# Gathering tokens for two experts at a time: the one-hot matrix becomes the stationary operand, and the gathered rows are turned afterwards

## The chip, the core and the metric

The kernel runs on one core of one Trainium2 chip. The metric is the device time in microseconds of one execution. TensorE (PE in the profile) multiplies, VectorE (DVE) and ScalarE (ACT) compute elementwise, and the queue of SyncE (SPq) issues most DMAs. PSUM has eight banks, here `bank0` to `bank7`, each of 128 partitions by 512 fp32 numbers.

## What is computed

One decoder layer for 256 prompt tokens and 8 sample tokens, all in fp32: a mixer (mLSTM and SSD heads), and behind it a mixture of 16 SwiGLU experts, of which each token uses two. The change lies in the mixture, which the reference writes in dense form:

```python
def per_row(args):
    xr, gr = args
    hg = jnp.einsum('sd,edf->sef', xr, p['w_gate'])
    hu = jnp.einsum('sd,edf->sef', xr, p['w_up'])
    return jnp.einsum('sef,efd->sd', jax.nn.silu(hg) * hu * gr[..., None], p['w_down'])
```

Here `xr` is the normalised token row (1024 numbers), `gr` its 16 gates, all but two of them zero, and each of the three matrices of an expert is 1024 by 1024 in fp32, 4 MiB.

## The kernel before

The mixer ends with the router. Then a loop over rounds runs; with these inputs every expert has at most 64 tokens (`CAP = 64` places), so there is one round. In it the sixteen experts follow one another, `x_` from 0 to 15, in four groups `q` of four, `e` being the number within the group.

**Gather.** `PX[token, place]` is a one-hot matrix: 1 where a token sits at a place of an expert. VectorE writes it by comparing ranks with a ramp (`places`, line 1543): first the places of group 0, later those of the other three groups. `xn` holds the normalised tokens, in three tiles of 128, 128 and 8 rows (`TOK`). `gather(q)` (line 2079) takes a 128x128 piece of `xn` as the stationary operand and streams 256 columns of `PX` past it (four experts of 64 places), for each of eight pieces of the model dimension and three token tiles: 24 matmuls into banks 0, 1, 6 and 7 (`GBANK`). The result is already feature by place, which is the form that the projections want. `gathered(q)` copies it to `XG` and multiplies it by the norm's gain, which is a number per partition there: four pieces by VectorE (line 1571), four by ScalarE (line 1071). It stands in front of expert 0 and in the last expert of groups 0, 1 and 2.

**Expert.** `project` (line 2107) multiplies `XG` with half a gate or up matrix: eight pairs of matmuls, of 64 stationary columns each, side by side in the array. ScalarE takes silu (line 1077), VectorE multiplies (line 1590), `hidden_rows` (line 2118) turns the product by four transposes, and line 2169 multiplies with the down matrix. Every second expert `scatter` (line 2129) adds the weighted rows back to the tokens `h_tok`, with VectorE at line 1581. In the order of TensorE the gate projection of the next expert stands in front of `hidden_rows` of this one, and its up projection behind this one's down product.

**Weights.** They come in halves of 2 MiB into six slots of `ring`. SyncE issues each half at line 604 (`half_matrix`), once a semaphore tells that TensorE is through with what the slot held: the first half of the down matrix of expert 0 goes into slot `A0` after `project(0, 0, 0)`, and so on round the slots. Before the loop six halves are loaded (gate and up of expert 0, gate of expert 1).

**Around the loop's start.** `keep_busy(n, b)` (line 2062) issues n matmuls of 512 columns whose result nobody reads; it is called with five in front of the router's counts and with two behind them. Then `rounds_of` loads the number of rounds into a register.

Of the kernel before, what the change touches and what calls it, by code (L numbers as in the profile page):

```python
# [21 lines left out]
P = 128  # L22
# [36 lines left out]
UNIT_SLOT = [0, 1, 2, 0, 1, 0, 1, 2, 0, 1, 2, 0, 1, 2]  # L59
GBANK = [0, 1, 6, 7]  # L60
A0, A1, B0, B1, C0_, C1_ = 3, 4, 5, 0, 1, 2
# [14 lines left out]
class Signals:  # L76


    def __init__(self, sem):
# [85 lines left out]
        self.qn_ready = sem("qn_ready")  # L165
        self.den_rows = sem("den_rows")
        self.ys_sq = sem("ys_sq")
# [34 lines left out]
        self.h_add = sem("h_add")  # L202
        self.y_ready = sem("y_ready")

        self.out_conv = sem("out_conv")
# [4 lines left out]
def program(nc, x_prompt, x_sample, C0, n0, m0, conv_a0, S0, conv_b0, meta, norm_mix, w_in,  # L210
# [4 lines left out]
    with ctx:  # L215
# [81 lines left out]

        XG = carve(arena, 0, KD, GW)
        PGT = carve(arena, 2048, 3, GW)
# [477 lines left out]
        def _(act):  # L777
# [288 lines left out]
            with act.Fori(0, nr) as r:  # L1066
                def gathered(q):

                    for k in (2, 3, 6, 7):
                        act.wait_ge(s.xg_ps, r * 16 + (4 * q + k // 2 + 1))  # L1070
                        a.activation(XG[:, k, :], bank[GBANK[k // 2]][:, (k % 2) * GW:(k % 2 + 1) * GW], ACT.Copy,
                                     scale=gain4[:, k:k + 1]).then_inc(s.xg_ready, 1)

# [4 lines left out]

                a.preload_act_table(ACT.Silu)
                gathered(0)  # L1080
                silu(0)
                for x_ in range(NX):
                    q, e = x_ // EPG, x_ % EPG
                    x = r * NX + x_
                    if e == 1:
                        for j in range(2):
                            act.wait_ge(s.pt_ps, r * 8 + (2 * q + j + 1))
                            a.activation(PT[:, 2 * q + j, :], bank[6 + j][:, 0:NOUT], ACT.Copy).then_inc(s.pt_ready, 1)
                    if e == 3 and q < EG - 1:
                        gathered(q + 1)  # L1090
                    act.wait_ge(s.ft_ps, x + 1)
                    ht = HT2 if x_ == NX - 1 else HT
                    a.activation(ht, bank[4][:, :].rearrange("p (k n) -> p k n", n=P), ACT.Copy).then_inc(s.ht_sb, 1)  # L1093
                    if x_ + 1 < NX:
                        silu(x_ + 1)
                    if x_ < NX - 2:
                        expert_out(act, lambda o, i: a.activation(o, i, ACT.Copy), x, e % 2, 1)  # L1097
                    if x_ == NX - 2:
                        a.preload_act_table(ACT.Sqrt)
# [27 lines left out]
        def _(dve):  # L1127
# [438 lines left out]
            with dve.Fori(0, nr) as r:  # L1566
                def gathered(q):

                    for k in (0, 1, 4, 5):
                        dve.wait_ge(s.xg_ps, r * 16 + (4 * q + k // 2 + 1))  # L1570
                        v.tensor_scalar(XG[:, k, :], bank[GBANK[k // 2]][:, (k % 2) * GW:(k % 2 + 1) * GW], gain4[:, k:k + 1], None, ALU.mult)\
                            .then_inc(s.xg_ready, 1)

                def scatter_add(j):

                    for n in range(6):
# [4 lines left out]
                        v.tensor_tensor(hv, hv, bank[6 + n % 2][0:m, :], ALU.add).then_inc(s.h_add, 1)  # L1581

                places(1, EG - 1)
                gathered(0)
                for x_ in range(NX):
# [4 lines left out]
                    v.tensor_tensor(AH.rearrange("p (k q) -> p q k", q=P), bank[2 * (e % 2) + 1][:, :].rearrange("p (q k) -> p q k", q=P),  # L1590
                                    SG.rearrange("p (q k) -> p q k", q=P), ALU.mult).then_inc(s.a_ready, 1)
                    if e % 2 == 0 and x_ >= 2:
                        scatter_add(x_ // 2 - 1)
# [10 lines left out]
                    if x_ == NX - 3:  # L1604
# [3 lines left out]
                        places(0, 1)  # L1608
                    if e == 3 and q < EG - 1:
                        gathered(q + 1)  # L1610
                    if x_ < NX - 2:
                        expert_out(dve, v.tensor_copy, x, e % 2, 0)

                expert_out(dve, v.tensor_copy, r * NX + NX - 2, 0, 0)
# [33 lines left out]
        def _(pe):  # L1648
# [425 lines left out]
            last.then_inc(s.rank_ps, 1)  # L2074
            keep_busy(2, 2)
            nr = rounds_of(pe)
            pe.wait_ge(s.xn2_ready, 3)
            with pe.Fori(0, nr) as r:
                def gather(q):

                    for b in range(4):
                        for k in (2 * b, 2 * b + 1):
                            o = bank[GBANK[b]][:, (k % 2) * GW:(k % 2 + 1) * GW]
                            for i, (_t0, m) in enumerate(TOK):
                                last = mm(o, xn[:, i, k * P:(k + 1) * P], PX[:, i, q * GW:(q + 1) * GW],  # L2085
                                          start=(i == 0), stop=(i == 2))
                        last.then_inc(s.xg_ps, 1)

                def weights(i, n):
# [4 lines left out]
                def project(x_, up, u):  # L2094

                    e = x_ % EPG
                    b = bank[2 * (e % 2) + up]
                    if up:
                        w = weights((B0, B1)[u], r * NX + (x_ + 1))
                    elif x_ == 0:  # L2100
                        w = weights((A0, A1)[u], r * NX + 1)
                    else:
                        w = weights((C0_, C1_)[u], r * (NX - 1) + x_)
                    for kk in range(4):
                        k = 4 * u + kk
                        for half in range(2):
                            last = mm(b[CAP * half:CAP * (half + 1), :], XG[:, k, e * CAP:(e + 1) * CAP],  # L2107
                                      w[:, kk, half * 512:(half + 1) * 512], start=(k == 0), stop=(k == KD - 1),
                                      skip_group_check=True)
# [24 lines left out]
                gather(0)  # L2134
                pe.wait_ge(s.xg_ready, r * 32 + 8)
                for up in range(2):
                    project(0, up, 0)
                    project(0, up, 1)
                for x_ in range(NX - 1):
                    q, e = x_ // EPG, x_ % EPG  # L2140
                    x = r * NX + x_
                    if e % 2 == 0 and x_ >= 2:
                        scatter(x_ // 2 - 1)
                    if e == 1:
# [6 lines left out]
                    if e == 3 and q < EG - 1:  # L2151
# [13 lines left out]
                    for u in range(2):  # L2165
# [7 lines left out]
                        if x_ == NX - 2 and u == 0:  # L2173
                            hidden_rows(NX - 1)
                    if x_ < NX - 2:
                        project(x_ + 1, 1, 0)
                        project(x_ + 1, 1, 1)
# [64 lines left out]
```

## Time and profile before

| | us |
|---|---|
| median of 3 runs | 831.11 |
| lowest and highest run | 830.98, 833.93 |
| the profiled execution's own time | 834.4 |
| its span, first to last instruction | 832.6 |
| first projection of expert 0 starts | 367.88 |
| first down half issued | 371.57 |

The rows in the section after the next one come from that one profiled execution. PE's busy time counts matmuls that overlap; one fp32 matmul is two records there, and a transpose is one. PEclk is the granted clock of TensorE: 1.00 is 2.4 GHz, 0.50 is 1.2 GHz. "Idle before" names what ended an engine's wait.

### The profile page before, as it was taken

Reading aid. Unit: us, or ns where it says so; the run is one execution under the profiler, and the core shown is the slowest. Engines: PE = TensorE matmul, PEld = TensorE weight load, DVE = VectorE, ACT = ScalarE, POOL = GpSimd, SP = SyncE. Lnnn points to the kernel's source line nnn. Section 1 sums busy time; section 2 is a strip of 40 time slices with the busy share of each in tenths; the row PEclk is TensorE's granted clock in tenths of the full one; section 3 lists DMA queues with packets and bytes.
Section 4 is the critical chain, followed back from the end, with each engine's and each line's share of the span. In section 5 each row is a group of like instructions: output and inputs, shape, how many; then the busy total and the mean of one; then the engine's idle time right before and its main releaser. Section 6 shows DMA issues by size and latency. Waiting matters only on the chain.

```text
span 832.6 us, 10118 instructions
## 1 busy us (share of the span) xinstructions
PE 784.8 (94%) x3825; PEld 420.2 (50%) x3825; DVE 284.6 (34%) x712; ACT 208.9 (25%) x585; POOL 29.3 (4%) x84
## 2 busy tenths in 40 slices
PE   7999999999999999999999999899999798998896
PEld 5877777776677788563323533224333235332232
DVE  4935436579988311420020130021020121121204
ACT  4246546638554100600100101000101000000013
POOL 7000000001000100000000000000000000000000
PEclk9999999999999999999999999999999999999998
DMA  9943645665885756319999999999999999999993
GB/s 258 335 145 85 218 133 194 197 233 150 249 271 175 282 240 264 127 32 432 427 426 427 427 427 427 428 428 427 430 427 428 428 427 428 428 427 425 428 410 136
DMA packets 75207, 264.16 MB, mean 317 GB/s; under 512 B 7270, under 2 KB 46442, under 8 KB 62856
## 3 DMA queue, kind: packets, MB, share of 16 engines
q1 hardware_dynamic: 73264, 259.02, 79.6%
q0 software_dynamic: 1680, 4.43, 1.5%
q8 instruction: 31, 0.51, 0.3%
q10 hardware_dynamic: 216, 0.07, 0.1%
q14 instruction: 16, 0.13, 0.0%
HBM read 251.68 MB, written 11.99 MB: 317 GB/s over the span
## 4 chain that ended last, share of the span: by engine, by line
PE 65%; DMA 24%; DVE 7%; ACT 3%; issue 1%; ACTq 0%; POOL 0%; SPq 0%; DVEq 0%; POOLq 0%
DMA ring<-in_w_up 21%; PE bank L2107 17%; PE bank L1710 10%; PE bank L1974 7%; PE bank L2169 6%; PE bank L2085 5%; PE bank L1698 4%; PE bank L2129 3%; DMA ring<-in_w_down 3%; PE bank L1792 2%; DVE h_tok L1285 2%; PE bank L1780 1%; PE bank L1853 1%; DVE xn L1235 1%; PE bank L2195 1%
## 5 line engine op out<-in xcount | busy, mean ns | idle before, releaser
L2107 PE MATMUL bank<-ring,arena 128*64 128x512 f32 x1024 | 230.6, 596 | 19.3 <-DMA ring<-in_w_up 14.8
L2107 PEld LDWEIGHTS bank<-ring,arena 128*64 128x64 f32 x1024 | 69.9, 137 | 162.8 <-issue 134.7
L1710 PE MATMUL bank<-arena,ring 128*128 128x280 f32 x448 | 113.4, 407 | 2.8 <-DVE arena L1426 1.5
L2169 PE MATMUL bank<-ring,arena 128*64 128x512 f32 x480 | 106.6, 594 | 8.5 <-DMA ring<-in_w_down 8.5
L1710 PEld LDWEIGHTS bank<-arena,ring 128*128 128x128 f32 x448 | 83.8, 191 | 27.2 <-issue 5.9
L458 DVE COPY arena<-bank 64x512 f32<-64x512 f32 x15 | 10.2, 683 | 219.6 <-PE bank L2169 219.6
L2169 PEld LDWEIGHTS bank<-ring,arena 128*64 128x64 f32 x480 | 34.0, 137 | 78.7 <-issue 64.7
L1590 DVE TENSOR_TENSOR arena<-bank,arena 128x512 f32<-128x512 f32 x16 | 16.8, 1052 | 136.3 <-PE bank L2107 136.3
L1974 PE MATMUL bank<-arena,ring 128*128 128x264 f32 x256 | 58.7, 388 | 0.0
L1974 PEld LDWEIGHTS bank<-arena,ring 128*128 128x128 f32 x256 | 48.1, 190 | 9.4 <-issue 1.5
L1093 ACT ACTIVATE arena<-bank 128x512 f32<-128x512 f32 x16 | 9.6, 597 | 172.0 <-PE bank L2118 172.0
L2085 PE MATMUL bank<-arena,xn 128*128 128x256 f32 x192 | 43.2, 386 | 0.0
L2085 PEld LDWEIGHTS bank<-arena,xn 128*128 128x128 f32 x192 | 37.0, 194 | 8.4 <-issue 3.5
L2129 PE MATMUL bank<-arena 128*128 128x512 f32 (+1 forms) x84 | 39.9, 610 | 0.0
L1097 ACT ACTIVATE arena<-bank 64x512 f32<-64x512 f32 x14 | 8.3, 592 | 96.4 <-PE bank L2169 96.4
L1235 DVE SCALAR_TENSOR_TENSOR xn<-arena,PV,xn 128x304 f32<-128x304 f32 x60 | 31.8, 531 | 1.4
L1581 DVE TENSOR_TENSOR h_tok<-h_tok,bank 128x512 f32<-128x512 f32 (+1 forms) x42 | 28.7, 683 | 8.1 <-PE bank L2129 8.1
L1698 PE MATMUL bank<-arena,ring 128*128 128x280 f32 x128 | 30.5, 400 | 0.0
L1320 DVE TENSOR_TENSOR shared<-bank,shared 128x416 f32<-128x416 f32 x24 | 13.9, 580 | 41.6 <-PE bank L1792 39.4
L1698 PEld LDWEIGHTS bank<-arena,ring 128*128 128x128 f32 x128 | 24.2, 190 | 5.8
L1273 DVE SCALAR_TENSOR_TENSOR shared<-ring,TM,mask 128x272 f32<-128x272 f32 (+2 forms) x72 | 21.3, 353 | 10.7 <-PE bank L1966 5.9
L2129 PEld LDWEIGHTS bank<-arena 128*128 128x128 f32 (+1 forms) x84 | 10.3, 155 | 28.8 <-DVE h_tok L1581 19.8
(357 smaller groups left out, 726.9 us busy)
## 6 DMA issues: line engine op xcount, KB each, us to landing
ring<-in_w_gate SPq DMA_DIRECT2D x32, 2048.0 KB, 18.4
ring<-in_w_up SPq DMA_DIRECT2D x32, 2048.0 KB, 23.2
ring<-in_w_down SPq DMA_DIRECT2D x30, 2048.0 KB, 21.6
ring<-in_w_in SPq DMA_DIRECT2D x9, 2048.0 KB, 9.2
out<-h_tok SPq DMA_DIRECT2D x16, 512.0 KB, 5.2
ring<-in_w_out SPq DMA_DIRECT2D x4, 2048.0 KB, 11.2
h_tok<-in_state_mlstm_C SPq DMA_DIRECT2D x8, 512.0 KB, 6.8
arena<-v_dram SPq DMA_DIRECT2D x8, 512.0 KB, 4.0
```

Of the source, the lines that this page charges most:

```text
L1235: ins = v.scalar_tensor_tensor(out=y, in0=src[:, c, j:j + W], scalar=PV[:, wj:wj + 1], in1=y, op0=ALU.mult, op1=ALU.add)
L1273: last = v.scalar_tensor_tensor(out=ARG[0:m, n % 2, BLK[j]:BLK[j] + w], in0=b[0:m, t0:NP], scalar=TM[0:m, j, key:key + 1], in1=mask[0:m, 0:w],
L1285: last = v.scalar_tensor_tensor(out=part, in0=rows(j), scalar=w(j), in1=part, op0=ALU.mult, op1=ALU.add)
L1581: v.tensor_tensor(hv, hv, bank[6 + n % 2][0:m, :], ALU.add).then_inc(s.h_add, 1)
L1590: v.tensor_tensor(AH.rearrange("p (k q) -> p q k", q=P), bank[2 * (e % 2) + 1][:, :].rearrange("p (q k) -> p q k", q=P), SG.rearrange("p ( ...
L1698: last = mm(bank[n % 4][:, 0:T], slot_k(UNIT_SLOT[u], 512)[:, k, o:o + P], hT[:, k, :], start=(k == 0), stop=(k == KD - 1))
L1710: last = mm(b[:, 0:T], slot_k(UNIT_SLOT[u], 512)[:, k, o:o + P], hT[:, k, :], start=(k == 0), stop=(k == KD - 1))
L1974: return mm(bank[dt][:, 0:NOUT], w[:, kc % 4, dt * P:(dt + 1) * P], src[:, kc % 8, META:T], start=(kc == 0), stop=(kc == 15), skip_group_c ...
L2085: last = mm(o, xn[:, i, k * P:(k + 1) * P], PX[:, i, q * GW:(q + 1) * GW], start=(i == 0), stop=(i == 2))
L2107: last = mm(b[CAP * half:CAP * (half + 1), :], XG[:, k, e * CAP:(e + 1) * CAP], w[:, kk, half * 512:(half + 1) * 512], start=(k == 0), sto ...
L2129: mm(bank[6 + n % 2][0:m, :], PT[:, j, t0:t0 + m], YE[:, half * 512:(half + 1) * 512], start=True, stop=True).then_inc(s.sc_out_ps, 1)
L2169: last = mm(bank[5][CAP * half:CAP * (half + 1), :], HT[:, kk, u * CAP:(u + 1) * CAP], w[:, kk, half * 512:(half + 1) * 512], start=(u == ...
```

## The change

The gather is made for a pair of experts `p` instead of a group of four, and with the operands exchanged. `gather(p)` takes 128 columns of `PX` (two experts) as the stationary operand and streams 512 columns of `xn` past it: two halves of the model dimension by three token tiles, six matmuls into banks 6 and 7. What comes out is place by feature. VectorE copies the low half and ScalarE the high half to `GT` (`rows_out`), `turn(p)` transposes `GT` in eight pieces of 128 into banks 0 and 1, and `gathered(p)` multiplies by the gain into one of two buffers `XG[p % 2]`: one VectorE instruction with a broadcast gain for the low half, four ScalarE instructions for the high half.

`gather(p)` for the next pair stands behind the down product of an even expert, ahead of the up projection of the odd one; `turn(p)` stands behind that up projection, ahead of the next even expert's gate projection. That projection's first half now waits for the low half of `XG` and its second half for the high half. The gathers of groups 1 to 3 are gone. `keep_busy(2, 2)` is gone. On VectorE `places(1, 3)` stands behind the copies for pair 0 instead of ahead of them.

```diff
-            keep_busy(2, 2)
-                def gather(q):
-                    for b in range(4):
-                        for k in (2 * b, 2 * b + 1):
-                            o = bank[GBANK[b]][:, (k % 2) * GW:(k % 2 + 1) * GW]
-                            for i, (_t0, m) in enumerate(TOK):
-                                last = mm(o, xn[:, i, k * P:(k + 1) * P], PX[:, i, q * GW:(q + 1) * GW],
-                                          start=(i == 0), stop=(i == 2))
+                def gather(p):
+                    for half in range(2):
+                        for i in range(3):
+                            last = mm(bank[6 + half][:, :], PX[:, i, p * P:(p + 1) * P], xn[:, i, half * 512:(half + 1) * 512],
+                                      start=(i == 0), stop=(i == 2))
                         last.then_inc(s.xg_ps, 1)
+                def turn(p):
+                    for half in range(2):
+                        pe.wait_ge(s.rows_high if half else s.rows_low, r * (NX // 2) + (p + 1 + (HA if half else 0)))
+                        for k in range(4):
+                            last = tr(bank[half][:, k * P:(k + 1) * P], GT[:, (4 * half + k) * P:(4 * half + k + 1) * P], ident[:, :])
+                        last.then_inc(s.turned_ps, 1)
...
+                    if x_ % 2 == 0 and not up:
+                        pe.wait_ge(s.xg_high if u else s.xg_ready, r * (NX // 2) + (x_ // 2 + 1 + (KD if u else 0)))
...
+                    if x_ % 2 == 1 and p < NX // 2:
+                        turn(p)
...
-                    if e == 3 and q < EG - 1:
-                        pe.wait_ge(s.p_ready, r * 2 + 2)
-                        pe.wait_ge(s.h_add, r * 48 + (12 * q + 6 + 4))
-                        gather(q + 1)
-                        pe.wait_ge(s.xg_ready, r * 32 + 8 * (q + 2))
...
+                    if x_ % 2 == 0 and p < NX // 2:
+                        pe.wait_ge(s.p_ready, r * 2 + 2)
+                        pe.wait_ge(s.h_add, r * 48 + (6 * (p - 1) + 4))
+                        pe.wait_ge(s.pt_ready, r * 8 + (2 * (p // 2)))
+                        gather(p)
...
+                def rows_out(p):
+                    dve.wait_ge(s.xg_ps, r * NX + (2 * p + 1))
+                    v.tensor_copy(GT[:, 0:512], bank[6][:, :]).then_inc(s.rows_low, 1)
+                def gathered(p):
+                    dve.wait_ge(s.turned_ps, r * NX + (KD + 2 * p + 1))
+                    v.tensor_tensor(XG[p % 2][:, 0:4, :], bank[0][:, :].rearrange("p (k n) -> p k n", n=P),
+                                    bc_last(gain4[:, 0:4], P), ALU.mult).then_inc(s.xg_ready, 1)
...
+                rows_out(0)
+                gathered(0)
                 places(1, EG - 1)
-                gathered(0)
```

TensorE at the loop's start, before. `E16` holds the chosen experts; the row at L2062 is `keep_busy`, L2085 the gather and L2107 the first projections.

```order
L2073 MATMUL bank0<-E16,before 8x16
L2062 MATMUL bank2<-arena,ident 128x512 x2
L421 TENSOR_LOAD rounds
...
L2085 MATMUL bank0<-arena,xn 128x256 x6
L2085 MATMUL bank1<-arena,xn 128x256 x6
L2085 MATMUL bank6<-arena,xn 128x256 x6
L2085 MATMUL bank7<-arena,xn 128x256 x6
...
L2107 MATMUL bank0<-ring,arena 64x512 x16
```

The same place now; L2103 is the gather, L2112 the turn, L2135 the projections.

```order
L2094 MATMUL bank0<-E16,before 8x16
L425 TENSOR_LOAD rounds
...
L2103 MATMUL bank6<-xn,arena 128x512 x3
L2103 MATMUL bank7<-xn,arena 128x512 x3
L2110 ISA
L2112 MATMUL bank0<-ident,arena 128x128 x4
L2110 REGISTER_ALU
L2112 MATMUL bank1<-ident,arena 128x128 x4
L2117 ISA
L2135 MATMUL bank0<-ring,arena 64x512 x16
```

Six matmuls of 512 columns and eight transposes stand where 24 matmuls of 256 columns stood, and nothing stands between the router's counts and the register load.

TensorE from the down product of expert 0 (L2195) on, now. L2180 are the transposes of `PGT`, which stood there before too.

```order
L2195 MATMUL bank5<-ring,arena 64x512 x16
L2202 REGISTER_ALU
L2103 MATMUL bank6<-xn,arena 128x512 x3
L2103 MATMUL bank7<-xn,arena 128x512 x3
L2135 MATMUL bank3<-ring,arena 64x512 x8
...
L2112 MATMUL bank0<-ident,arena 128x128 x4
L2110 REGISTER_ALU
L2112 MATMUL bank1<-ident,arena 128x128 x4
L2176 ISA
```

The gather of pair 1 now splits the down product of expert 0 from the up projection of expert 1, and its turn precedes the gate projection of expert 2; before, neither place held a gather.

VectorE at the loop's start, before and then now: L1543 and L1556 are `places`, L1571 and L1588 the products with the gain, L1583 the copy of rows.

```order
L1543 TENSOR_TENSOR arena<-iota,rank 128x768 x2
L1543 TENSOR_TENSOR arena<-iota,rank 8x768
L1570 ISA
L1571 TENSOR_SCALAR arena<-bank0,gain4 128x256 x2
L1570 REGISTER_ALU
L1571 TENSOR_SCALAR arena<-bank6,gain4 128x256 x2
```

```order
L1583 COPY arena<-bank6 128x512
L1587 REGISTER_ALU
L1588 TENSOR_TENSOR arena<-bank0,gain4 128x512
L1556 TENSOR_TENSOR arena<-iota,rank 128x768 x2
L1556 TENSOR_TENSOR arena<-iota,rank 8x768
```

The three wide comparisons moved behind the copy and the product of pair 0.

## Rows read from the trace of the kernel before

**Rows 1.** The page: busy time by engine, and GB/s in 40 slices.

```profile
PE 784.8 (94%) x3825; PEld 420.2 (50%) x3825; DVE 284.6 (34%) x712; ACT 208.9 (25%) x585; POOL 29.3 (4%) x84
...
GB/s 258 335 145 85 218 133 194 197 233 150 249 271 175 282 240 264 127 32 432 427 426 427 427 427 427 428 428 427 430 427 428 428 427 428 428 427 425 428 410 136
```

**Rows 2.** Busy time by stretch; the last columns are clock, DMA share and GB/s.

```profile
core 0: us, PE busy (x) PEld busy (x) DVE busy (x) ACT busy (x) POOL busy (x), PEclk, DMA share, GB/s
...
371.50:376.00 4.50, 4.50 (x24) 1.49 (x22) 0.00 (x0) 0.60 (x1) 0.00 (x0) 1.00 0.80 280
...
457.30:575.40 118.10, 110.30 (x481) 40.72 (x479) 17.74 (x27) 9.60 (x18) 0.00 (x0) 1.00 1.01 427
575.40:693.80 118.40, 110.27 (x481) 40.67 (x479) 17.75 (x27) 9.60 (x18) 0.00 (x0) 1.00 1.01 428
693.80:813.70 119.90, 112.60 (x502) 42.45 (x500) 19.95 (x33) 11.48 (x20) 0.00 (x0) 1.00 1.01 424
```

**Rows 3.** Waits of TensorE from 457 to 576: sum, times, longest.

```profile
PE bank L2107 <- DMA ring<-in_w_up: 4.3, 4, 1.3
PE bank L2169 <- DMA ring<-in_w_down: 2.5, 2, 1.2
PE bank L2107 <- ACT arena L1071: 1.0, 1, 1.0
```

**Rows 4.** Timeline of TensorE round the loop's start: start, duration, line, count, wait.

```profile
349.38 0.94 PE L2068 MATMUL bank<-E,ones 128*128 128x16 f32 x6 [1.12 <-DVE E L1519]
...
351.94 3.78 PE L2062 MATMUL bank<-arena,ident 128*128 128x512 f32 x4
355.52 11.34 PE L2085 MATMUL bank<-arena,xn 128*128 128x256 f32 x48
367.88 7.52 PE L2107 MATMUL bank<-ring,arena 128*64 128x512 f32 x34 [1.02 <-ACT arena L1071]
```

**Rows 5.** Timeline of VectorE and of ScalarE at the same place.

```profile
352.56 1.08 DVE L1543 TENSOR_TENSOR arena<-iota,rank 128x256 f32<-128x256 f32 x3
...
356.53 2.68 DVE L1543 TENSOR_TENSOR arena<-iota,rank 128x768 f32<-128x768 f32 x3 [1.12 <-issue]
...
366.90 0.84 ACT L1071 ACTIVATE arena<-bank,gain 128x256 f32<-128x256 f32 x2 [4.34 <-PE bank L2085]
```

**Rows 6.** Granted clock in short stretches (first two with all engines, then TensorE alone).

```profile
350.00:350.40 0.40, 0.40 (x4) 0.37 (x4) 0.04 (x1) 0.40 (x1) 0.00 (x0) 0.93 0.00 0
...
357.00:357.50 0.50, 0.50 (x4) 0.41 (x3) 0.50 (x2) 0.00 (x0) 0.00 (x0) 0.83 0.00 0
...
53.00:54.00 1.00, 1.00 (x8) 0.69 0.99 377
...
204.00:208.00 4.00, 4.00 (x19) 0.63 0.50 131
```

**Rows 7.** Groups by shape, from 367 on: busy time, mean ns, idle before.

```profile
L2107 PE MATMUL bank<-ring,arena 128*64 128x512 f32 x1024 | 230.6, 596 | 19.3 <-DMA ring<-in_w_up 14.8 <-ACT arena L1071 4.1 <-DMA ring<-in_w_gate 0.4
...
L2085 PE MATMUL bank<-arena,xn 128*128 128x256 f32 x144 | 31.9, 381 | 0.0
...
L1581 DVE TENSOR_TENSOR h_tok<-h_tok,bank 128x512 f32<-128x512 f32 x28 | 19.2, 687 | 4.9 <-PE bank L2129 4.9
L1590 DVE TENSOR_TENSOR arena<-bank,arena 128x512 f32<-128x512 f32 x16 | 16.8, 1052 | 136.3 <-PE bank L2107 136.3
...
L2118 PE MATMUL bank<-ident,arena 128*128 128x128 f32 x64 | 10.5, 286 | 0.0
...
L1093 ACT ACTIVATE arena<-bank 128x512 f32<-128x512 f32 x16 | 9.6, 597 | 172.0 <-PE bank L2118 172.0
```

**Rows 8.** Issues of SyncE: the first after the pause, and all issues' landing times.

```profile
371.57 3.76 SPq L604 DMA_DIRECT2D ring<-in_w_down  x2
...
DMA to landing us min/median/max: 7.7/21.4/25.6
```

**Rows 9.** The chain that ended last, near its end: start, us, what.

```profile
792.51 21.12 DMA ring<-in_w_down
```

More of the change, by code:

```diff
@@ L165, in __init__ @@
         self.qn_ready = sem("qn_ready")
-        self.den_rows = sem("den_rows")
+        self.rows_low = sem("rows_low")
         self.ys_sq = sem("ys_sq")
@@ L203, in __init__ @@
         self.y_ready = sem("y_ready")
+        self.rows_high = self.k_sb
+        self.turned_ps = self.q_ps
+        self.xg_high = self.z_sig
         self.out_conv = sem("out_conv")
@@ L296, in program @@
         YB = carve(arena, 12860, KD, T)
-        XG = carve(arena, 0, KD, GW)
+        XG = [carve(arena, i * KD * P, KD, P) for i in range(2)]
+        GT = carve(arena, 2816, D)
         PGT = carve(arena, 2048, 3, GW)
@@ L1066, in _ @@
             with act.Fori(0, nr) as r:
[L1067 to L1072, printed above, removed]
+                def rows_out(p):
+                    act.wait_ge(s.xg_ps, r * NX + (2 * p + 2))
+                    a.activation(GT[:, 512:D], bank[7][:, :], ACT.Copy).then_inc(s.rows_high, 1)
+                def gathered(p):
+                    act.wait_ge(s.turned_ps, r * NX + (KD + 2 * p + 2))
+                    for k in range(4, KD):
+                        last = a.activation(XG[p % 2][:, k, :], bank[1][:, (k - 4) * P:(k - 3) * P], ACT.Copy, scale=gain4[:, k:k + 1])
+                    last.then_inc(s.xg_high, 1)
                 def silu(x_):
@@ L1084, in _ @@
                     x = r * NX + x_
+                    p = x_ // 2 + 1
+                    if x_ % 2 == 1 and p < NX // 2:
+                        gathered(p)
                     if e == 1:
@@ L1097, in _ @@
                         expert_out(act, lambda o, i: a.activation(o, i, ACT.Copy), x, e % 2, 1)
+                    if x_ % 2 == 0 and p < NX // 2:
+                        rows_out(p)
                     if x_ == NX - 2:
@@ L1566, in _, with rows_out, gathered @@
             with dve.Fori(0, nr) as r:
[L1567 to L1572, printed above, removed]
+                def rows_out(p):
+                    dve.wait_ge(s.xg_ps, r * NX + (2 * p + 1))
+                    v.tensor_copy(GT[:, 0:512], bank[6][:, :]).then_inc(s.rows_low, 1)
+                def gathered(p):
+                    dve.wait_ge(s.turned_ps, r * NX + (KD + 2 * p + 1))
+                    v.tensor_tensor(XG[p % 2][:, 0:4, :], bank[0][:, :].rearrange("p (k n) -> p k n", n=P),
+                                    bc_last(gain4[:, 0:4], P), ALU.mult).then_inc(s.xg_ready, 1)
                 def scatter_add(j):
@@ L1591, in _ @@
                                     SG.rearrange("p (q k) -> p q k", q=P), ALU.mult).then_inc(s.a_ready, 1)
+                    p = x_ // 2 + 1
+                    if x_ % 2 == 1 and p < NX // 2:
+                        gathered(p)
                     if e % 2 == 0 and x_ >= 2:
@@ L1608, in _ @@
                         places(0, 1)
-                    if e == 3 and q < EG - 1:
-                        gathered(q + 1)
                     if x_ < NX - 2:
                         expert_out(dve, v.tensor_copy, x, e % 2, 0)
+                    if x_ % 2 == 0 and p < NX // 2:
+                        rows_out(p)
                 expert_out(dve, v.tensor_copy, r * NX + NX - 2, 0, 0)
@@ L2106, in project @@
                         for half in range(2):
-                            last = mm(b[CAP * half:CAP * (half + 1), :], XG[:, k, e * CAP:(e + 1) * CAP],
+                            last = mm(b[CAP * half:CAP * (half + 1), :], XG[x_ // 2 % 2][:, k, (e % 2) * CAP:(e % 2 + 1) * CAP],
                                       w[:, kk, half * 512:(half + 1) * 512], start=(k == 0), stop=(k == KD - 1),
@@ L2134, in _ @@
                 gather(0)
-                pe.wait_ge(s.xg_ready, r * 32 + 8)
+                turn(0)
                 for up in range(2):
@@ L2143, in _ @@
                         scatter(x_ // 2 - 1)
+                    p = x_ // 2 + 1
+                    if x_ % 2 == 1 and p < NX // 2:
+                        turn(p)
                     if e == 1:
@@ L2174, in _ @@
                             hidden_rows(NX - 1)
+                    if x_ % 2 == 0 and p < NX // 2:
+                        pe.wait_ge(s.p_ready, r * 2 + 2)
+                        pe.wait_ge(s.h_add, r * 48 + (6 * (p - 1) + 4))
+                        pe.wait_ge(s.pt_ready, r * 8 + (2 * (p // 2)))
+                        gather(p)
                     if x_ < NX - 2:
```

4 lines of the change are left out of this document (1 added, 3 removed).

## The prediction

> **What bounds the kernel now.** I read the page first. TensorE is busy for 94% of the span, which looks like the bound, but the line of GB/s shows a stretch at 427 from the nineteenth slice nearly to the end, and a hole of 32 GB/s just ahead of it [rows 1]. The table by stretch says the same for each group of four experts: 118.1 and 118.4 us at a full DMA share [rows 2]. Four experts need 24 halves of 2 MiB, 50.3 MB, and at 427 GB/s that is 117.9 us. So the groups are as long as their weights take to come. The waits of TensorE agree: in one group it waits 4.3 + 2.5 = 6.8 us for weights and 1.0 us for the copies of the gather [rows 3]. TensorE's own work is thus some 110.3 us of 118.1, and it has 6.8 us to spare per group, 3.4 per pair of experts. The engines never run dry either: half of the transfers land over 21.4 us after their issue [rows 8], where one alone needs 2.097 MB / 427 GB/s = 4.9 us, so about four are queued, and the chain still shows such a wait, 21.12 us, just ahead of the end [rows 9].
>
> What then sets the end is when this stream starts. All six slots are full when the experts begin, so the next transfer waits for `project(0, 0, 0)`, which starts at 367.88 [rows 4]; its issue is at 371.57 [rows 8], and the DMA engines pick up behind it [rows 2]. Whatever the first projection gains, the whole stream gains, as long as TensorE keeps its spare time; whatever is gained or lost later, up to the spare time, is worth nothing.
>
> **The loop's start, step by step.** Before: the router's matmuls end at 351.94, `keep_busy` runs 351.94 to 355.5, the gather until 355.52 + 11.34 = 366.86, and the first projection starts at 367.88, 1.02 us later [rows 4].
>
> Removing `keep_busy(2, 2)`: two matmuls of 512 columns, 3.6 us, but the gather also needs the first places, which VectorE writes until 352.56 + 1.08 = 353.64 [rows 5]. The register load and the jump into the loop, 1.12 us on VectorE [rows 5], would be done by 351.94 + 1.1 = 353.1, ahead of that. With 0.25 us for the semaphore and the first weight load (my estimate) the gather starts at 353.9 instead of 355.5: **1.6 us earlier**.
>
> The new gather: the old one streams 24 x 256 = 6144 columns for four experts, the new one 6 x 512 = 3072 for two. A record of 256 columns takes 31.9 us / 144 = 0.222 us at full clock [rows 7], so 12 records of 512 take at most 12 x 0.443 = 5.3, against 48 x 0.222 = 10.6 before. Only half of the work stands ahead of expert 0.
>
> The clock. It fell to half at about 350.4, after a wait of 1.12 us and matmuls of 16 columns, and it came back near 357.1, TensorE having multiplied without a break since 351.94 [rows 4, 6]. Before, 1.6 us of the gather ran at 1.2 GHz, which cost 0.8: 10.6 + 0.8 = 11.4, as seen. Now the gather itself starts the unbroken stretch. If the clock still comes back at 357.1, 3.2 us of the gather are slow and cost 1.6, in all 6.9. If it comes back as long after the start of the unbroken stretch as it did before, that is at 359.1, it costs 2.6, in all 7.9. If it doesn't come back during the gather, that takes 10.6. I take 7.4, between the first two, since the row of before has one such recovery: the gather ends at 353.9 + 7.4 = 361.3 instead of 366.9.
>
> The Trainium skill's page "TensorE: Matmul & The Clock Gate" (Part 1: The HAM clock gate) says that the slow clock is the default and that sustained activity releases it. By that rule the removed matmuls were useful for their warmth, and only a longer slow piece of the gather pays for them; the trace agrees that the clock rose during an unbroken stretch, and the loss is the 0.8 against 1.6 to 2.6 above.
>
> Copy, turn, product: VectorE's copy of the low half hides beside the second half of the gather. The high half's copy is ScalarE's, 0.60 us at 128x512 [rows 7]. The first four transposes run meanwhile. The last four follow; a group of four is 10.5 us / 16 = 0.66 us [rows 7]. VectorE's product of the low half starts some 0.7 us after the gather and takes 0.69, if it is like the sum at L1581, or 1.05, if a broadcast costs as much as the reordered product at L1590 [rows 7]; I take 0.69, since its operands are read in order. So both chains end 0.6 + 0.66 + 0.2 for the handovers = 1.5 us after the gather (1.8 with the slower product) instead of 1.02. ScalarE's four pieces of the high half take some 1.3 us more (I estimate 0.3 each, below the 0.42 of its pieces of 256 columns [rows 5]) and hide beside `project(0, 0, 0)`, 3.7 us; uncovered they would cost 1.3. Moving `places(1, 3)`, 2.68 us [rows 5], behind the product keeps VectorE free for this; its places are read first by pair 2, tens of us later, so it costs nothing.
>
> Sum: 361.3 + 1.5 = 362.8 against 367.88, so the first projection and the stream behind it start **5.1 us earlier**.
>
> **The rest of the loop.** Gathers: seven more of 5.3 against three of 10.6, per group of four the same 10.6 us. The gather needs VectorE's last additions and the copies of `PT`, both done an expert earlier, so no wait. It stands ahead of an up projection, where TensorE often waits for weights, so it partly fills waits. The copies of its rows hide beside that up projection, 6.9 us.
>
> Turns: two groups of transposes, 1.1 to 1.3 us per pair. Then a new wait, ahead of the even expert's gate projection. VectorE takes the odd expert's product (1.05) and then the gain product (0.69 to 1.05), so `XG` is ready 2.0 to 2.3 us after the up projection, of which the turn covers 1.1: 0.9 to 1.2 us of waiting. Before, the gate projection covered VectorE's product. Queued behind this wait are the gate projection, and by its slots SyncE's next gate and down halves; with four transfers queued [rows 8], three of them behind the one under way, they have about 15 us of room. Per group of four: 2 x (1.2 + 1.1) - 1.0 for the old wait = 3.6 us more of TensorE's time, out of 6.8 spare [rows 3]. 3.2 us per group, **1.6 per pair**, are left, so the stream stays the bound and all of this costs nothing. In the first pairs TensorE comes later by the two extra gathers, up to 8 us, inside the room of the queue. The tail behind the last weights is untouched.
>
> So the profiled execution would go from 834.4 to 829.3 us, and against the median of 831.11 the forecast is **826.0 us**, faster by 0.6%.
>
> **Rivals.** *The clock stays low through the start.* The gather then takes 10.6 us (to 364.5), the turn and products some 2.2 (366.7), and the 3.7 us of `project(0, 0, 0)` become 7.3: the slot is free at 374.0 instead of 371.6, and the kernel takes 833.5, 2.4 us more than before. Between this and the forecast lie a late recovery, or a fall during the turn, that leave 1 to 4 us, that is 827 to 830. Against it: the clock did recover during a dense stretch [rows 6]. Together they make the case of less than 4.2 us.
>
> *The clock does not fall.* If the emptier stretch happens to keep 2.4 GHz, the gather takes 5.3 from 353.9 and the projection starts at 360.7, 7.2 us earlier: 823.9. For it speaks only that the fall at 350.4 was brief in its cause; the gap to 353.9 is now longer, which speaks against it.
>
> *TensorE becomes the bound.* Each turn with its wait is 2.3 us of light or no work ahead of each even expert. Light stretches did cost clock before: at 53.3, and at 204 to 208, where 4 us ran at 0.63, a loss of about 1.5 us [rows 6]; the fall from 350.4 to 357.1 would cost dense work 3.4. At 1.5 per turn nothing shows, as 1.6 is spare. At 3.4 each pair is 1.8 over, seven make 12.6, less the 5.1 from the start: 7.5 slower, 838.6 us. It decides from 1.6 us per pair on, wherever these come from. Against it: waits of 1.0 to 1.3 us between dense work left the clock at 1.00 in all the groups [rows 2, 3].
>
> The Trainium skill, same page (Part 4: PE-mode transpose), says that a transpose doesn't count as a busy TensorE in the way a matmul does. By that rule the turn widens the quiet stretch, which is this rival; the row at 53.0, where TensorE is busy with small matmuls and transposes and the clock falls all the same, leans its way.
>
> *The change does not shorten the start.* The columns per expert are the same, and the turn is extra; were the gather of pair 0 held up by something the trace doesn't show (the jump into the loop, over 2 us on TensorE instead of 1.1), each us of that is lost one for one. It belongs to the second case.
>
> **How the numbers follow.** Forecast, 4.2 to 6 us gained: 0.58. Clock does not fall, over 6 us gained: 0.07. Less than 4.2 us gained or up to 4.1 lost (rival one, a late jump): 0.28. TensorE the bound and over 4.2 us lost: 0.07. A measurement of this kernel can tell about 0.5%, 4.2 us. Faster 0.65, same 0.28, slower 0.07. The range reaches from the second case's 824.0 to 829.8, which takes in the larger part of the third; left out are the fourth case and the slow end of the third.
>
> **What the new profile would show.** No L2062 row behind the router's counts; gather start near 353.9; clock back between 357 and 359; first projection near 362.8 and first down half near 366.5; the stream at 427 GB/s from there, groups still 118 us; a wait of 0.9 to 1.2 us for VectorE ahead of each even expert; 3 us of waits for weights per group. It would be wrong if TensorE's waits for weights vanish, if the groups grow beyond 118 us, or if the clock is below 1.00 within them.

## The result, and the profile after

| | before | after |
|---|---|---|
| median (20 runs each) | 833.41 us | 829.79 us |
| lowest, highest | 830.91, 836.26 | 827.86, 834.46 |
| ratio, 95% interval | | 0.9958 (0.9947 to 0.9970) |
| the profiled execution's own time | 834.4 us | 830.45 us |
| span | 832.6 us | 828.7 us |

The change makes the kernel faster by 0.42%, 3.5 us, with an interval of 2.5 to 4.4 us. The forecast was 5.1 us, to 826.0 us. Its working took the gain from a profiled execution of 834.4 us and took it off the median of 831.11 us of the three runs shown; 17 further runs put that median at 833.41. Of the 3.8 us between 826.0 and the measured 829.79, 2.3 come from that starting value and 1.5 from the gain.

The page of the changed kernel, busy time and GB/s, answers to [rows 1].

```profile
PE 791.3 (95%) x3789; PEld 408.0 (49%) x3789; DVE 288.1 (35%) x712; ACT 215.2 (26%) x609; POOL 29.3 (4%) x84
...
GB/s 258 302 171 94 189 163 198 145 286 125 256 268 191 294 168 336 130 75 429 429 429 427 427 427 429 429 425 429 425 429 428 429 428 429 425 426 427 429 409 136
```

TensorE works 6.5 us longer than before, and the kernel is shorter. The slice ahead of the stream moved 75 GB/s instead of 32, since the stream starts earlier within it.

The table by stretch of the changed kernel, columns as in [rows 2]:

```profile
454.00:572.00 118.00, 115.76 (x492) 39.29 (x490) 18.44 (x27) 11.59 (x25) 0.00 (x0) 1.00 1.01 428
572.00:690.00 118.00, 111.94 (x472) 37.44 (x470) 18.43 (x27) 11.18 (x24) 0.00 (x0) 1.00 1.01 428
690.00:810.00 120.00, 112.81 (x496) 38.18 (x494) 20.02 (x32) 12.46 (x25) 0.00 (x0) 1.00 1.01 424
```

The stream still runs at 424 to 428 GB/s, and the clock is 1.00 in every group. TensorE's waits over the whole loop of the changed kernel (sum, times, longest):

```profile
PE bank L2135 <- DMA ring<-in_w_up: 11.2, 10, 1.5
PE bank L2135 <- DVE arena L1588: 2.4, 3, 0.8
PE bank L2195 <- DMA ring<-in_w_down: 1.8, 3, 0.7
```

It waited 23.7 us for weights there before, and waits 13.0 now. The turns, and seven gathers of 5.4 us where three of 10.6 stood, filled the difference, and the time did not suffer.

The start of the loop, TensorE's timeline in the changed kernel, against [rows 4]:

```profile
351.75 0.94 PE L2089 MATMUL bank<-E,ones 128*128 128x16 f32 x6 [1.12 <-DVE E L1532]
...
353.58 0.20 PE L2094 MATMUL bank<-E,before 8*8 8x16 f32 x2
355.55 7.11 PE L2103 MATMUL bank<-xn,arena 128*128 128x512 f32 x12 [1.77 <-DVE arena L1556]
362.50 0.60 PE L2112 MATMUL bank<-ident,arena 128*128 128x128 f32 x4
363.35 0.66 PE L2112 MATMUL bank<-ident,arena 128*128 128x128 f32 x4 [0.25 <-ACT arena L1074]
363.97 8.38 PE L2135 MATMUL bank<-ring,arena 128*64 128x512 f32 x38
```

The first row begins the router's counts, which depend on everything ahead of them and on nothing in the change. They begin at 351.75, 2.37 us later than in [rows 4]. From them to the first projection it is 363.97 - 351.75 = 12.22 us, where the profile of before has 367.88 - 349.38 = 18.50. The two profiles thus show 6.28 us gained in the loop's start and 2.37 us lost in the mixer, which the change does not touch. Most of that loss is the clock's: in the changed kernel's profile it stood at 0.72 from 15 to 20 us, and at 1.00 there in the profile of before. Added up over all that stands ahead of the counts, the granted clock's distance from full speed comes to 3.4 us in the profile of before and to 5.1 us in that of the changed kernel, which is 1.7 of the 2.37. Over all the profiles below the counts begin between 349.1 and 352.5 us, whatever the kernel, and the same sum goes with them: 3.4 us where they begin at 349.1 to 349.4, 5.1 at 350.8 to 351.8, 6.8 at 352.3 to 352.5. So the measure to compare by is the time from the counts to the first projection, and behind it the time from there to the end:

| kernel | counts begin | first projection | counts to projection | projection to end of span |
|---|---|---|---|---|
| before, as in [rows 4] | 349.38 | 367.88 | 18.50 | 464.72 |
| after | 351.75 | 363.97 | 12.22 | 464.73 |

The second piece is equal to 0.01 us. That left the first piece to explain: 6.28 us in this pair, 3.5 us in the comparison of runs, whose interval of 2.5 to 4.4 us does not reach 6.28.

### The profile page after: what moved, and what is told of

Same layout as the page of the kernel before. It is cut to its first block, busy times and chain, and to the rows that moved or that the text cites. A ratio compares the mean times of both kernels' runs of the same rounds, so it can differ in the third digit from the quotient of the medians.

```text
span 828.7 us, 10100 instructions
## 1 busy us (share of the span) xinstructions
PE 791.3 (95%) x3789; PEld 408.0 (49%) x3789; DVE 288.1 (35%) x712; ACT 215.2 (26%) x609; POOL 29.3 (4%) x84
## 4 chain that ended last, share of the span: by engine, by line
PE 72%; DMA 17%; DVE 7%; ACT 2%; issue 1%; POOL 1%; SPq 0%; ACTq 0%; DVEq 0%; POOLq 0%
PE bank L2135 19%; DMA ring<-in_w_up 14%; PE bank L1731 10%; PE bank L2195 8%; PE bank L1995 7%; PE bank L2103 5%; PE bank L2157 4%; PE bank L1719 4%; DMA ring<-in_w_down 3%; PE bank L1813 2%; DVE h_tok L1298 2%; PE bank L1801 1%; PE bank L1678 1%; PE bank L1874 1%; DVE xn L1248 1%
## 5 line engine op out<-in xcount | busy, mean ns | idle before, releaser
L2135 PE MATMUL bank<-ring,arena 128*64 128x512 f32 x1024 | 230.4, 597 | 13.7 <-DMA ring<-in_w_up 11.2
L2135 PEld LDWEIGHTS bank<-ring,arena 128*64 128x64 f32 x1024 | 69.6, 137 | 156.4 <-issue 136.0
L2195 PE MATMUL bank<-ring,arena 128*64 128x512 f32 x480 | 106.2, 593 | 1.8 <-DMA ring<-in_w_down 1.8
L2195 PEld LDWEIGHTS bank<-ring,arena 128*64 128x64 f32 x480 | 34.2, 137 | 70.7 <-issue 65.0
L2103 PE MATMUL bank<-xn,arena 128*128 128x512 f32 x96 | 45.0, 620 | 1.8 <-DVE arena L1556 1.8
L2103 PEld LDWEIGHTS bank<-xn,arena 128*128 128x128 f32 x96 | 18.2, 196 | 27.8 <-issue 27.8
```

The costliest lines, as they stand in the source:

```text
L2103: last = mm(bank[6 + half][:, :], PX[:, i, p * P:(p + 1) * P], xn[:, i, half * 512:(half + 1) * 512], start=(i == 0), stop=(i == 2))
L2135: last = mm(b[CAP * half:CAP * (half + 1), :], XG[x_ // 2 % 2][:, k, (e % 2) * CAP:(e % 2 + 1) * CAP], w[:, kk, half * 512:(half + 1) * 51 ...
L2195: last = mm(bank[5][CAP * half:CAP * (half + 1), :], HT[:, kk, u * CAP:(u + 1) * CAP], w[:, kk, half * 512:(half + 1) * 512], start=(u == ...
```

## The experiments

The theory was now: what counts is the start of the first projection, and how much the change gains there depends on where TensorE's clock falls. The rivals: the removed dummy matmuls are the gain; TensorE has become the bound; the clock plays no part.

**The dummy matmuls put back (e1).**

```diff
+            keep_busy(2, 2)
             nr = rounds_of(pe)
```

> The changed kernel with the two dummy matmuls of keep_busy(2, 2) put back between the router's counts and the loop. Theory 'warmth': in the profile of the changed kernel TensorE stands idle from 353.78 to 355.55 and the clock falls at 355.9, during the gather. Two matmuls at 2.4 GHz take 1.7 us and fit into that gap, so the gather starts where it does now and runs at full clock: up to 1.8 us are gained over the changed kernel, ratio to the kernel before 0.994 to 0.996. Theory 'removal is the gain': where the clock has already fallen the two take 3.6 us and the gather starts 1.7 us later than in the changed kernel: ratio 0.998.

Measured: ratio 0.9949 (0.9929 to 0.9968). TensorE's timeline in e1:

```profile
352.34 0.94 PE L2089 MATMUL bank<-E,ones 128*128 128x16 f32 x6 [1.12 <-DVE E L1532]
...
354.30 1.98 PE L2083 MATMUL bank<-arena,ident 128*128 128x512 f32 x4
356.13 5.41 PE L2104 MATMUL bank<-xn,arena 128*128 128x512 f32 x12
...
362.86 12.67 PE L2136 MATMUL bank<-ring,arena 128*64 128x512 f32 x58
```

The gather starts 3.79 us after the counts begin, as in the changed kernel (3.80): the dummies took nothing away. It lasts 5.41 us instead of 7.11, and the first projection comes 10.52 us after the counts, 1.70 sooner. The ratio leans the same way, but its interval overlaps that of the changed kernel, so the runs alone do not show a gain.

**The dummy matmuls taken out of the kernel before (e2).**

```diff
-            keep_busy(2, 2)
```

> The kernel before, with keep_busy(2, 2) taken out and nothing else changed. Theory 'removal is the gain': the gather starts 1.6 us earlier and the end moves as far, less up to 0.8 to 1.7 us for a longer slow piece of the gather: ratio 0.998 to 1.000. Theory 'warmth': the old gather of 10.6 us loses up to 1.7 us more to the slow clock, ratio 1.000 to 1.001. Either way the new gather has to carry nearly all of the 0.42% of the change.

Measured: ratio 1.0016 (1.0000 to 1.0033). TensorE's timeline in e2:

```profile
349.14 0.94 PE L2068 MATMUL bank<-E,ones 128*128 128x16 f32 x6 [1.12 <-DVE E L1519]
...
352.94 12.26 PE L2084 MATMUL bank<-arena,xn 128*128 128x256 f32 x48 [1.76 <-DVE arena L1543]
366.22 9.23 PE L2106 MATMUL bank<-ring,arena 128*64 128x512 f32 x42 [1.02 <-ACT arena L1071]
```

The wait of 1.76 us takes the place of the dummies, and the gather lasts 12.26 us, with the clock at 0.50 from 354 to 356. The removal alone gains nothing and by the ratio costs a little. From the counts to the projection it is 17.08 us, 1.42 less than the 18.50 of the first profile, where the ratio shows no gain at all. This was the first sign that 18.50 was not usual.

**Was the profile of before a usual one? (e7)** The kernel before, unchanged, in another execution.

> The kernel before, unchanged, looked at once more. The profile that the forecast rests on shows the clock falling at 350.4, while the router's counts run, 18.5 us from the start of those counts to the first projection, and its time of 834.4 is 3.3 us above the median of the runs then shown. Theory 'unlucky profile': in other executions the clock holds through the counts, the two dummy matmuls take 1.8 us instead of 3.6 and the gather 10.6: 15.4 us from the counts to the first projection. Theory 'typical profile': 18.5 us again. In either case 464.6 us from the first projection to the end of the span.

TensorE's timeline in it:

```profile
350.94 0.94 PE L2068 MATMUL bank<-E,ones 128*128 128x16 f32 x6 [1.12 <-DVE E L1519]
...
352.91 1.98 PE L2062 MATMUL bank<-arena,ident 128*128 128x512 f32 x4
354.74 10.62 PE L2085 MATMUL bank<-arena,xn 128*128 128x256 f32 x48
366.38 8.80 PE L2107 MATMUL bank<-ring,arena 128*64 128x512 f32 x40 [1.02 <-ACT arena L1071]
```

The clock is at 1.00 from 344 to 372 us here, the four records of the dummies take 1.98 us instead of 3.78, and 15.44 us pass from the counts to the projection; behind it 831.0 - 366.38 = 464.6 again. The same instructions of the kernel before thus have at least two courses, a fast one of 15.44 us and a slow one of 18.50, 3.06 us apart, and the forecast was worked out from the slower. Against the faster one the change gains 15.44 - 12.22 = 3.2 us, close to the 3.5 of the runs.

**The old gather with the clock held (e10), the new gather with the clock held (e3, and again as e11).** All have six dummies ahead of the counts and two behind.

```diff
-            keep_busy(5, 0)
+            keep_busy(6, 0)
```

> The kernel before with six instead of five dummy matmuls ahead of the router's counts, so that the clock holds until the gather. It differs from e3_keep_filled (ratio 0.9926) in the gather alone. Theory 'unlucky profile': 15.4 us from the counts to the first projection in every execution, ratio 0.997 to 0.999, and 4.9 us more than e3_keep_filled, the price of the old gather at full clock (18.5 less than 6144 columns for the new one's 3072, plus copy, turn and product). Theory 'typical profile': as much as 3 us off, ratio 0.996.

> The changed kernel with keep_busy(2, 2) back and with six instead of five dummy matmuls ahead of the router's counts, which fill the wait of 1.12 us before them with 0.85 us. Theory 'warmth': the clock stays at 1.00 through the gather, the gather takes 5.3 us, and the first projection starts some 10.5 us after the router's counts begin instead of 12.2: 1.8 us off the changed kernel, ratio 0.993 to 0.995, and less spread between executions. Theory 'clock plays no part': ratio 0.996 as the changed kernel.

> The kernel of e3_keep_filled once more (six dummy matmuls ahead of the router's counts, two behind them), beside e12. Theory 'warmth': 10.5 us from the counts to the first projection, as 5.4 us of gather at full clock give, ratio 0.993 to 0.995, below the changed kernel's 0.9958.

Measured: e10 0.9998 (0.9985 to 1.0012), e3 0.9926 (0.9900 to 0.9952), e11 0.9936 (0.9914 to 0.9959). TensorE's timeline in e10, then in e3:

```profile
352.47 0.94 PE L2068 MATMUL bank<-E,ones 128*128 128x16 f32 x6 [0.26 <-DVE E L1519]
...
354.43 1.98 PE L2062 MATMUL bank<-arena,ident 128*128 128x512 f32 x4
356.26 10.62 PE L2085 MATMUL bank<-arena,xn 128*128 128x256 f32 x48
367.91 2.37 PE L2107 MATMUL bank<-ring,arena 128*64 128x512 f32 x10 [1.02 <-ACT arena L1071]
```

```profile
349.17 0.94 PE L2089 MATMUL bank<-E,ones 128*128 128x16 f32 x6 [0.26 <-DVE E L1532]
...
351.13 1.98 PE L2083 MATMUL bank<-arena,ident 128*128 128x512 f32 x4
352.96 5.41 PE L2104 MATMUL bank<-xn,arena 128*128 128x512 f32 x12
...
359.69 15.67 PE L2136 MATMUL bank<-ring,arena 128*64 128x512 f32 x72
```

In e10 the projection comes 367.91 - 352.47 = 15.44 us behind the counts, as in e7. In e3 and e11 it is 10.52 us. The exchange of operands with its turn is thus worth 4.92 us where the clock holds on both sides (4.9 were expected). The expected ratio of e10, 0.997 to 0.999, was missed: that kernel is no faster than the one before. By its interval it gains at most 1.2 us, where it would gain 3.06 if the slow course were usual and the sixth dummy prevented it, as in its one profile. So the clock most likely holds through the gather in most executions of the kernel before. The expectation weighed the slow course too heavily, and its words on the gather's columns were loose: the figure of 4.9 is 15.4 less 10.5.

e3 and e11, one and the same kernel, have the lowest medians of this study, 826.65 and 828.51. Their intervals overlap that of the change, so the comparison of runs does not show them to be better; but from the counts to the projection it is 10.52 us in all three profiles with the new gather and the two dummies (e1, e3, e11) and 12.03 to 12.22 in all five without them (after, e4, e5, e6, e12).

**Which gap takes the clock (e12).** Six dummies ahead, none behind.

> The changed kernel with six instead of five dummy matmuls ahead of the router's counts, and none behind them. Theory 'the gap behind the counts takes the clock': TensorE is still idle for 1.8 us ahead of the gather, with 1.8 us of 16-column matmuls before it, so the clock falls in many executions during the gather: 11 to 12.2 us from the counts to the first projection, ratio 0.995 to 0.996. Theory 'the wait ahead of the counts takes the clock': 10.5 us, ratio 0.993 to 0.995 as e11_filled_again.

Measured: ratio 0.9959 (0.9943 to 0.9975). TensorE's timeline in e12:

```profile
349.20 0.94 PE L2089 MATMUL bank<-E,ones 128*128 128x16 f32 x6 [0.26 <-DVE E L1532]
...
353.00 7.11 PE L2103 MATMUL bank<-xn,arena 128*128 128x512 f32 x12 [1.76 <-DVE arena L1556]
```

The wait ahead of the counts is filled, and the gather still takes 7.11 us; 12.22 us in all, exactly the changed kernel's. In e1 it was the other way round: the wait ahead of the counts stood open at 1.12 us, the gap behind them was filled, and the gather took 5.41 us. So in the new kernel it is the gap behind the counts that takes the clock, in the profiles at hand.

**VectorE's comparisons back ahead of the copy (e4).**

```diff
+                places(1, EG - 1)
                 rows_out(0)
                 gathered(0)
-                places(1, EG - 1)
```

> The changed kernel with VectorE's three wide comparisons (2.68 us) put back ahead of the copy and product of pair 0. They would run from about 358.3 to 361.0, and the copy of the low half until 361.7, still inside the gather, which ends at 362.7. Theory: hidden, the time stays at the ratio of the changed kernel, 0.996. Rival: if the copy is late, the turn starts later by up to 1.1 us: ratio 0.997.

Measured: ratio 0.9957 (0.9940 to 0.9973). VectorE's timeline in e4:

```profile
357.34 2.69 DVE L1556 TENSOR_TENSOR arena<-iota,rank 128x768 f32<-128x768 f32 x3 [1.12 <-issue]
359.95 0.67 DVE L1583 COPY arena<-bank 128x512 f32<-128x512 f32 x1
361.98 0.69 DVE L1588 TENSOR_TENSOR arena<-bank,gain 128x512 f32<-128x512 f32 x1 [1.35 <-PE bank L2112]
```

The gather of that execution ends at 361.5, so the copy is still early. Moving the comparisons gained nothing here. In e1 the gather ends 1.5 us earlier, measured from the counts, and there this order might count; that was not tried.

**How much time TensorE has to spare (e5, e6).** One or four dummies of 512 columns behind each of the seven later turns:

```diff
                     if x_ % 2 == 1 and p < NX // 2:
                         turn(p)
+                        for _ in range(4):
+                            mm(bank[4][:, :], ident[:, :], xn[:, 0, 0:512], start=True, stop=True, skip_group_check=True)
```

> The changed kernel with one dummy matmul of 512 columns (0.86 us) behind each of the seven later turns. In groups 2 and 3 of the changed kernel TensorE waits 5.3 and 6.3 us per group for weights, 2.6 to 3.2 per pair. Theory 'the stream sets the end': nothing is lost, ratio 0.996. Rival 'TensorE is the bound by now': 7 x 0.86 = 6 us are lost, ratio 1.003.

> The changed kernel with four dummy matmuls (3.4 us) behind each of the seven later turns, 24 us in all. TensorE waits for weights for 13.0 us over the whole loop. Theory 'the stream sets the end while TensorE has time to spare': the waits vanish, about 24 - 13 = 11 us are lost, ratio 1.009, with up to 4 us less if part of the spare time before was used by the backlog of the first groups. A loop without such a bound would lose 24 us, ratio 1.025.

Measured: e5 0.9963 (0.9945 to 0.9982), e6 1.0024 (1.0007 to 1.0041). In e5 the 6 us vanish. In e6 the stretches and the landing times read:

```profile
454.00:572.00 118.00, 118.00 (x487) 40.98 (x486) 18.43 (x27) 11.42 (x24) 0.00 (x0) 1.00 1.01 428
572.00:690.00 118.00, 118.00 (x487) 40.99 (x486) 18.44 (x27) 11.42 (x24) 0.00 (x0) 1.00 1.01 428
690.00:815.00 125.00, 125.00 (x534) 43.76 (x534) 20.73 (x33) 13.30 (x26) 0.00 (x0) 1.00 0.99 414
```

```profile
DMA to landing us min/median/max: 7.7/14.5/20.2
```

The same row of the changed kernel:

```profile
DMA to landing us min/median/max: 7.7/21.6/26.2
```

TensorE never waits for weights any more, and the median load lands 14.5 us after its issue instead of 21.6: TensorE has become the bound, although the stream still moves 428 GB/s in two of the groups. From the first projection (363.98) to the end of the span (834.0) it is 470.0 us, 5.3 more than in the changed kernel. So the bound does turn over, but 24.0 us of added work cost 5.3, not 11. The added work fills the 13.0 us of waits for weights and the 2.4 us of waits for VectorE; that leaves 8.6, of which 3.3 are not accounted for. The listed waits may be short, since they start at a modelled end; that was not tested.

## Why the prediction was wrong, point by point

**What bounds the kernel: right.** In the ten profiles whose turns carry no added work the span ends 464.5 to 464.9 us after the first projection, in both kernels and with or without dummies, while the first projection itself moves from 359.7 to 367.9. e5 adds 6 us of work to the loop, and the same holds (464.8). TensorE is busy for 95% and its 6.5 us of extra work cost nothing.

**"5.1 us earlier": this is the step that failed.** In place of it the runs show 3.5 us. Its largest miss is the term of 1.6 us for the removed dummies, which measured nothing. Against the common course of before the terms read:

| term | forecast | after against e7 |
|---|---|---|
| gather starts earlier | 1.6 | 3.80 - 3.80 = 0.0 |
| gather is shorter | 11.3 - 7.4 = 3.9 | 10.62 - 7.11 = 3.5 |
| from the gather to the projection | 1.0 - 1.5 = -0.5 | 1.02 - 1.31 = -0.3 |
| sum | 5.1 | 3.2 |

The sum took the kernel before at 18.50 us from the counts to the first projection. That is 3.06 us more than in e7, because of the half clock: 0.59 for the counts, 1.75 for the dummies and 0.72 for the gather. Both e7 and e10 show 15.44 us, and e10's ratio of 0.9998 speaks for this as the common course. The times agree: with the earliest counts seen (349.1), 18.50 us, the shortest rest (464.5) and the 1.7 us by which a run's time at least exceeds its span, the slow course can't take less than about 833.8 us, and 11 of the 20 runs of the kernel before lie below that. The error was to take the clock's fall at 350.4 for a property of the kernel. The time of the execution would not have told: 834.4 us came of the slow course with counts at 349.38, and e10's profiled execution took 834.23 in the fast course with counts at 352.47. Nor was the sum right for the slow course itself: against that profile the changed kernel gained 6.28 us, since there the counts ran at full clock too (0.59), and start, gather and handovers were shorter than forecast. That 5.1 lies between 3.2 and 6.28 is no merit of its terms.

**"Removing `keep_busy(2, 2)`: 1.6 us earlier": wrong for the common course.** The 1.6 us rested on dummies that ran at half clock. In the common course the two take 1.8 us and fit between the counts and the places; the gather starts 3.8 us after the counts with them (e1, e7) and without them (the changed kernel, e2).

**The clock in the new gather: right in size, by another course.** 7.4 us were taken, between 6.9 and 7.9; it took 7.11. But the forecast had the clock already down when the gather starts. The granted clock in the changed kernel:

```profile
355.00:356.00 1.00, 0.45 (x1) 0.36 (x2) 0.90 (x6) 0.98 (x3) 0.00 (x0) 0.86 0.00 0
356.00:357.00 1.00, 1.00 (x2) 0.33 (x1) 0.86 (x7) 0.46 (x1) 0.00 (x0) 0.50 0.00 0
...
359.00:360.00 1.00, 1.00 (x4) 0.52 (x3) 0.00 (x0) 0.00 (x0) 0.00 (x0) 0.93 0.00 0
```

It fell only after the gather had started, at about 355.7, and came back at 359.1. But where this was priced as 1.6 to 2.6 us against 0.8 us before, the common course of before pays nothing, so it costs the change the full 1.7 us, a third of what the exchange brings. The Trainium skill, "TensorE: Matmul & The Clock Gate" (Part 1: The HAM clock gate), has the slow clock as the default and sustained activity as what lifts it; e1, e3 and e12 lean the same way, with 5.41 us of gather where the dummies stand behind the counts and 7.11 where they do not.

**Copy, turn, product: right.** 1.5 us were forecast from the gather's end to the projection, and it is 363.97 - 362.66 = 1.31. VectorE's product takes 0.67 us, the lower of the two bounds, and `places` is hidden in either order (e4).

**The turn inside the experts: right in kind, and cheaper than said.** The new wait for VectorE is 0.8 us and comes three times, not 0.9 to 1.2 us seven times. Ahead of experts 2, 6, 10 and 14 the transposes of `PGT` follow the turn and cover it. In the changed kernel, ahead of expert 4, where nothing covers it:

```profile
460.72 1.09 PE L2112 MATMUL bank<-ident,arena 128*128 128x128 f32 x8
462.63 1.94 PE L2135 MATMUL bank<-ring,arena 128*64 128x512 f32 x8 [0.82 <-DVE arena L1588]
```

Of waits for weights the changed kernel has none in the first group, 1.4 us in the second, 5.3 in the third and 6.3 in the fourth. Forecast were 3.2 us in every group: the mean is met, but the first two groups, where TensorE comes late, have far less.

**The rivals.** The measured gain lies in the case of less than 4.2 us, but by neither of its mechanisms: the clock did not stay low through the start, and the jump into the loop was not late. "The clock does not fall" did not occur without the dummies and is what e1 and e3 produce by keeping them; e1's 10.52 us are 7.98 less than the slow course and 4.92 less than the fast one, so the 7.2 us of that rival hold against neither. TensorE did not become the bound: the clock is 1.00 in all the groups, although a turn of 1.09 us and a wait of 0.82 stand between dense matmuls. The Trainium skill, "TensorE: Matmul & The Clock Gate" (Part 4: PE-mode transpose), has transposes count for less as activity of TensorE; here the turns did not bring the clock down. The price of that rival was too high as well: 3.4 us per pair were to cost 7.5 after the gain, but 3.4 us of dummies per pair (e6) ended only 0.24% above the kernel before.

None of the signs of being wrong that the prediction names occurred: over the loop the waits for weights are still there, the groups take 118 us, and the clock is 1.00 in them. They all look at the groups of experts, and the miss lay ahead of them.

**Left open.** How often the kernel before takes its slow course was not counted beyond the bound above; of the three profiles with the old gather and the two dummies (the first, e7 and e10) two show the fast one. Why e6 loses 3.3 us less than the listed waits account for is open. The mixer's own differences between executions, some 3.3 us, go with its clock, as said above; what decides where the clock falls there was not studied.

## What to carry to other kernels

Before a gain is worked out from one profiled execution, take a second profile of the same kernel and compare the stretch that the change touches, and the granted clock in it: here that would have shown 15.44 us beside 18.50. The time of the execution is no substitute, since other stretches have differences of their own. Where weights stream at full rate, as here, what moves the first consumer of the stream moves the end, and work added later is free until the waits are used up (here 6 us were free, and 24 were not). Dummy matmuls that fit into a wait ahead of dense work took no time here, and the gather behind them was 1.7 us shorter in the profiles; the comparison of runs does not separate the two.

## What was not expected of the hardware

The clock's fall is not tied to a place in the program. In the profile of the kernel before it came at 350.4, during matmuls of 16 columns; in the changed kernel at 355.7, after the gather had started; in e4 within the wait ahead of the gather (0.56 from 354 to 356 us, where the gather starts at 354.59); in e7 it never came, with the same waits of TensorE. Where it falls decides between 15.44 and 18.50 us for the same instructions. With the two dummies behind the counts it held through the gather in five profiles of six (e1, e3, e7, e10, e11, but not the first of the kernel before); without them it fell in all six (after, e2, e4, e5, e6, e12).
